# Half-width products in the delta rule's block inverse of a hybrid diffusion step

**Profiler page.** One profiled execution on the slowest core, in us unless ns is written; L12 is line 12 of the kernel. 1 busy time (PEld: TensorE's weight loads), 2 busy tenths in 40 slices (PEclk: granted clock), 3 DMA queues, 4 the chain that ended last, 5 costly groups with the idle time before them and its releaser, 6 DMA issues.

```text
span 1377.5 us, 14527 instructions
## 1 busy us (share of the span) xinstructions
PE 806.2 (59%) x5010; PEld 483.5 (35%) x5010; DVE 830.0 (60%) x2095; ACT 288.2 (21%) x706; POOL 746.4 (54%) x788
## 2 busy tenths in 40 slices
PE   4899979988968998776587055101550026500354
PEld 2857768845535686443177011000110001100010
DVE  1623327998794497775058979799308960099301
ACT  3554414541323553323001000001100010000000
POOL 0010002126467654447766667776777777777673
PEclk9999999999989999889899577555785556855687
DMA  9674456789979988899999999999999999999996
GB/s 385 248 259 184 191 221 266 272 357 363 360 299 408 349 337 342 285 374 390 407 414 408 409 409 409 409 410 404 382 409 409 409 410 409 409 409 410 410 409 256
DMA packets 120729, 492.47 MB, mean 358 GB/s; under 512 B 13393, under 2 KB 14289, under 8 KB 115665
## 3 DMA queue, kind: packets, MB, share of 16 engines
q0 software_dynamic: 111056, 404.28, 74.8%
q1 hardware_dynamic: 9600, 87.26, 16.2%
HBM read 488.86 MB, written 2.62 MB: 357 GB/s over the span
## 4 chain that ended last, share of the span: by engine, by line
PE 30%; DMA 27%; POOL 24%; issue 10%; DVE 5%; ACT 3%; SPq 0%; POOLq 0%; DVEq 0%; ACTq 0%
PE bank L1393 28%; POOL big L1009 12%; DMA big<-in_eu,consts 10%; POOL big L998 9%; DMA big<-in_ev,idx 6%; DMA big<-in_ev,rowT 5%; DMA wring<-in_wch 4%; DMA big<-in_eu,idx 2%; DVE big L2162 2%; POOL wring L1009 1%; PE bank L1413 1%; PE bank L1399 1%; POOL hT L1009 1%; POOL hT L998 1%; DMA rowT<-in_msk 1%
## 5 line engine op out<-in xcount | busy, mean ns | idle before, releaser
L2162 DVE CUSTOM_DVE_ANT_0 big<-big,hnow 128x1024 f32<-128x1024 f32 x312 | 377.7, 1220 | 201.7 <-DMA big<-in_eu,consts 183.8
L1393 PE MATMUL bank<-big,W 128*32 128x512 f32 x1256 | 240.2, 814 | 170.9 <-DMA big<-in_ev,rowT 87.1
L998 POOL DMA_INDIRECT big<-in_eu,consts x236 | 222.9, 945 | 79.0 <-issue 50.3
L1009 POOL DMA_INDIRECT big<-in_ev,rowT x196 | 190.9, 974 | 84.2 <-issue 55.9
L1399 PE MATMUL bank<-consts,tok 128*128 128x128 f32 x30 | 5.9, 312 | 286.1 <-DVE tok L2177 286.1
L1393 PEld LDWEIGHTS bank<-big,W 128*32 128x32 f32 x1256 | 51.0, 131 | 325.5 <-issue 311.1
L1393 PE MATMUL bank<-hT,wring 128*128 128x128 f32 (+1 forms) x1088 | 154.7, 306 | 14.5 <-issue 6.6
L1393 PEld LDWEIGHTS bank<-hT,wring 128*128 128x128 f32 x1088 | 146.9, 203 | 25.0 <-issue 12.3
L1393 PE MATMUL bank<-big 128*128 128x128 f32 x992 | 131.4, 281 | 18.4 <-DVE big L1952 10.3
L998 POOL DMA_INDIRECT big<-in_eu,idx x76 | 72.3, 952 | 127.8 <-DVE coef L2162 81.4
L1009 POOL DMA_INDIRECT big<-in_ev,idx x118 | 112.4, 952 | 45.0 <-issue 30.5
(11 more groups left out here) (303 smaller groups left out, 1242.6 us busy)
## 6 DMA issues: line engine op xcount, KB each, us to landing
wring<-in_wch SPq DMA_DIRECT2D x32, 2048.0 KB, 10.6
big<-in_wch SPq DMA_DIRECT2D x6, 1536.0 KB, 9.2
big<-in_eu,consts POOLq DMA_INDIRECT x236, 10.8
big<-in_ev,rowT POOLq DMA_INDIRECT x196, 8.4
tok<-in_wch SPq DMA_DIRECT2D x6, 512.0 KB, 10.3
big<-in_ev,idx POOLq DMA_INDIRECT x118, 8.9
xs<-in_x SPq DMA_DIRECT2D x1, 1536.0 KB, 6.7
out_y<-xs SPq DMA_DIRECT2D x3, 512.0 KB, 6.4
```

The costliest lines, as they stand in the source:

```text
L998: nc.gpsimd.indirect_dma_start(row(slot), None, eu, bass.IndirectOffsetOnAxis(ap=idx[t][:, n:n + 1], axis=0)).then_inc(rows_in[slot], 16)
L1009: nc.gpsimd.indirect_dma_start(row(slot), None, ev, bass.IndirectOffsetOnAxis(ap=rowT[t][:, n:n + 1], axis=0)).then_inc(rows_in[slot], 16)
L1393: return nc.tensor.matmul(out, lhsT, rhs, start=first, stop=last)
L2162: V.tensor_tensor_reduce(row(slot), row(slot), hnow[:, :], 1.0, 0.0, ALU.mult, ALU.add, coef[t % 2][:, n:n + 1]).then_inc(dot_ready, 1)
```

**Timings so far.**

- median of 3 runs: 1379.94 us (1375.57 to 1380.5)
- profiled execution: 1379.26 us, span 1377.5 us
- PE (TensorE matmul) busy: 806.2 us, 59%
- DVE (VectorE) busy: 830.0 us, 60%
- ACT (ScalarE) busy: 288.2 us, 21%
- POOL (GpSimd, issues the gathers) busy: 746.4 us, 54%
- moved by DMA: 492.47 MB, 357 GB/s over the span, 404.28 MB of it by the gathers' queue
- rate in most slices from 0.58 of the span on: 409 GB/s
- ACT copy out of PSUM, 128x512: 596 ns, mean

**Computes.**

```python
lmat = jnp.where(strict, jnp.einsum('nbhid,nbhjd->nbhij', kb, kc) * decay, 0.0)
eye = jnp.broadcast_to(jnp.eye(C, dtype=f32), lmat.shape)
tmat = lax.linalg.triangular_solve(eye + lmat, eye, left_side=True, lower=True, unit_diagonal=True)
u = jnp.einsum('nbhij,nbhjd->nbhid', tmat, vc * bc[..., None])
w = jnp.einsum('nbhij,nbhjd->nbhid', tmat, kb * jnp.exp(gcum)[..., None])
...
q = (hf @ w_pq).reshape(T, PEER_HEADS, 2, PEER_DK // 2)
...
act = jnp.einsum('td,nd->tn', hf, expert_u)
...
return (dense @ expert_v).reshape(B, S, D)
```

**Patch.** At each level above 0 only one of every two blocks of columns alters. Each product now reads just those 64 columns a head of its right operand (a strided access), and writes them packed, 64 a head, into PSUM; the mask is applied to these columns only, and the copies write only these columns of TM and TT. The other columns of PM, which hold the identity, are written by a new ScalarE copy after each level's copies, with a semaphore (`unit_ready`) on which the next level's products wait. A semaphore that two engines had shared (`modulated`) is split in two. The estimates of these steps and the scheduler's two tables are replaced (most factors of `SCALE` differ, and `EARLIER` has new entries and new amounts), so the order of steps on every engine may differ.

```diff
-SCALE = {
...
+SCALE = {
...
-EARLIER = {
...
+EARLIER = {
...
                 if lv:
-                    add(("dn_p", t, d, lv), ("PE", 0, 0.9, ("dn_p", t, d, lv), 1), ("DVE", 0.7), after=[("dn_t", t, d, lv - 1)])
+                    add(("dn_p", t, d, lv), ("PE", 0, 0.7, ("dn_p", t, d, lv), 1), ("DVE", 0.45), after=[("dn_t", t, d, lv - 1)])
...
-                add(("dn_t", t, d, lv), ("PE", 0, 1.8 if two else 0.9 if lv else 0.5, ("dn_t", t, d, lv), 2 if two else 1),
-                    ("ACT", 1.25 if 0 < lv < LEVELS - 1 else 0.65), after=[("dn_p", t, d, lv)])
+                add(("dn_t", t, d, lv), ("PE", 0, 1.35 if two else 0.7 if lv else 0.5, ("dn_t", t, d, lv), 2 if two else 1),
+                    ("ACT", 1.35 if 0 < lv < LEVELS - 1 else 1.0 if lv == 0 else 0.5), after=[("dn_p", t, d, lv)])
...
+        def blocks_of(ap, lv, odd):
+            return ap.rearrange("p (b w s) -> p w b s", w=2, s=1 << lv)[:, odd]
+        def packed(ap, lv):
+            return ap[:, 0:256].rearrange("p (b s) -> p b s", s=1 << lv)
...
 # ScalarE
             def dn_t(t, d, lv):
                 pi = PAIR_OF[t, d]
+                if lv == 0:
+                    evac(TM[pi][d], ("T", t, d, lv), t_ready, ("T", t, d, lv))
+                else:
+                    if lv < LEVELS - 1:
+                        evac(blocks_of(TM[pi][d], lv, d), ("T", t, d, lv), t_ready, ("T", t, d, lv),
+                             src=packed(ps("T", t, d, lv), lv))
+                    evac(blocks_of(TT[pi][d], lv, 1 - d), ("TT", t, d, lv), t_ready, ("TT", t, d, lv),
+                         src=packed(ps("TT", t, d, lv), lv))
                 if lv < LEVELS - 1:
-                    evac(TM[pi][d], ("T", t, d, lv), t_ready, ("T", t, d, lv))
-                if lv:
-                    evac(TT[pi][d], ("TT", t, d, lv), t_ready, ("TT", t, d, lv))
+                    n = lv + 1
+                    nc.scalar.activation(blocks_of(PM[pi][d], n, 1 - d).rearrange("p (h b) s -> p h b s", h=4),
+                                         blocks_of(ident, n, 1 - d).unsqueeze(1).to_broadcast([P, 4, 64 >> n, 1 << n]), ACT.Copy
+                                         ).then_inc(*unit_ready.next(t, d, n))
...
 # TensorE
+            def half_heads(job, l, r, lv, odd):
+                b = begin(*job)
+                for h in range(4):
+                    s = slice(h * P, (h + 1) * P)
+                    ins = mm(b[:, h * 64:h * 64 + 64], l[:, s], blocks_of(r[:, s], lv, odd))
+                end(ins, *job)
...
-                per_head(("P", t, d, lv), [(LT[pi][d], TM[pi][d])])
+                half_heads(("P", t, d, lv), LT[pi][d], TM[pi][d], lv, d)
...
+                    pe.wait_ge(*unit_ready.at(t, d, lv))
                     if lv < LEVELS - 1:
-                        per_head(("T", t, d, lv), [(TT[pi][d], PM[pi][d])])
-                    per_head(("TT", t, d, lv), [(PM[pi][d], TT[pi][d])])
+                        half_heads(("T", t, d, lv), TT[pi][d], PM[pi][d], lv, d)
+                    half_heads(("TT", t, d, lv), PM[pi][d], TT[pi][d], lv, 1 - d)
...
 # VectorE
-                V.tensor_tensor(heads(PM[pi][d]), heads(ps(*job)[:, :]), rep(level_mask(d, lv), 4), ALU.mult
+                V.tensor_tensor(blocks_of(PM[pi][d], lv, d).rearrange("p (h b) s -> p h b s", h=4),
+                                packed(ps(*job), lv).rearrange("p (h b) s -> p h b s", h=4),
+                                blocks_of(level_mask(d, lv), lv, d).unsqueeze(1).to_broadcast([P, 4, 64 >> lv, 1 << lv]), ALU.mult
                                 ).then_inc(*reads(p_ready, (t, d, lv), *job))
...
```

More of the change, by code:

```diff
@@ L161, in at @@
         return self.sem, self.counts.at.get((self.name,) + key, 1)
-SCALE = {'dn_scores': 0.8, 'channels': 1.0, 'x_turn': 0.9, 'key_score': 1.3, 'score': 0.8, 'dn_decay': 0.7, 'dn_p': 1.3, 'top_key': 0.9, 'gu': 1.1, 'chosen': 1.1, 'top_pair': 0.9, 'coef': 1.0, 'resid': 1.2, 'norm': 0.8, 'head_norm': 1.1, 'pair_sums': 1.3, 'dn_v': 0.7, 'key_norm': 1.1, 'key_scale': 1.2, 'z_gate': 1.1, 'silu': 0.8, 'c_turn': 0.9, 'dn_vb': 0.7, 'first_states': 1.3, 'v_batch': 0.8, 'mod_turn': 0.9, 'gate_in': 1.2, 'dn_done': 1.2, 'qk_turn': 0.8, 'h_load': 0.9, 'dn_kd': 0.9, 'experts': 1.0, 'o_turn': 1.0, 'expert_rows': 0.8, 'lam': 1.0, 'h_turn': 1.1, 'da_turn': 1.1, 'subkeys': 1.3, 'pads': 0.7, 'caches': 1.0, 'dn_qg': 1.2, 'fill': 1.0, 'decay': 1.3, 'dn_o': 1.2, 'modulate': 1.0, 'mod': 1.0, 'dn_s': 1.0, 'slot_gates': 1.3, 'take': 1.3, 'dn_scale': 0.9, 'dn_w': 0.9, 'diff': 1.2, 'last_norm': 1.3, 'w_out': 1.0}
@@ L166 @@
-EARLIER = {('experts', 0, 0, 0): 600.0, ('experts', 1, 0, 0): 15.0, ('experts', 1, 0, 1): 50.0, ('v_batch', 0, 0, 15): 100.0, ('dn_done', 2, 1): 100.0, ('dn_done', 1, 0): 50.0, ('coef', 1, 0): 200.0, ('qk_turn', 2): 75.0, ('dn_scores', 1, 0): 30.0, ('value', 2, 3): 100.0, ('dn_p', 1, 1, 3): 75.0, ('o_turn', 2): 400.0, ('query', 3, 1): 300.0, ('top_key', 0, 0): 300.0, ('mod', 5): 30.0, ('value', 1, 3): 30.0, ('experts', 2, 0, 1): 150.0, ('top_key', 2, 0): 400.0, ('token', 1, 2): 200.0, ('resid', 0, 1): 400.0, ('mod', 9): 15.0, ('experts', 0, 0, 1): 50.0, ('experts', 0, 1, 0): 30.0, ('query', 3, 0): 300.0, ('modulate', 1): 200.0, ('query', 1, 0): 15.0, ('dn_scores', 2, 1): 100.0, ('pads', 1): 50.0, ('score', 0, 1): 15.0, ('key_scale', 1): 30.0, ('mod', 11): 100.0, ('key_norm',): 50.0, ('h_turn', 0): 400.0, ('chosen', 0, 0, 1, 0): 75.0, ('gate', 0, 1, 1): 75.0, ('silu', 8, 0): 50.0, ('token', 0, 0): 200.0, ('token', 2, 1): 400.0, ('mod_turn', 3): 600.0, ('head_norm', 2, 1): 600.0, ('x_turn', 1, 1): 50.0, ('dn_w', 2, 0): 75.0, ('fill', 2, 0, 0): 75.0, ('token', 3, 2): 75.0, ('dot', 2, 10): 150.0, ('last_norm', 0): 75.0, ('dot', 0, 111): 300.0, ('diff', 2, 0): 30.0, ('chosen', 2, 0, 0, 1): 50.0, ('key_score', 2, 2): 300.0, ('dn_decay', 2, 1): 15.0, ('take', 2): 30.0, ('dn_v', 2, 1): 50.0, ('h_turn', 1): 75.0, ('x_turn', 1, 0): 150.0, ('mod', 2): 600.0, ('z_gate', 2): 300.0, ('channels', 11, 0): 300.0, ('dn_scale', 2, 0): 30.0, ('fill', 1, 1, 3): 400.0, ('dn_s', 2, 1): 50.0, ('key_score', 3, 2): 150.0, ('slot_gates', 1, 1): 30.0, ('slot_gates', 2, 1): 400.0, ('chosen', 0, 0, 1, 1): 30.0, ('dn_qg', 2, 1): 75.0, ('norm', 1, 1): 15.0, ('dn_t', 1, 0, 0): 15.0, ('lam',): 300.0, ('mod_turn', 0): 200.0, ('dn_s', 1, 0): 15.0, ('chosen', 2, 0, 1, 0): 75.0, ('query', 0, 1): 15.0, ('mod', 0): 15.0, ('dot', 1, 57): 300.0, ('resid', 2, 0): 400.0, ('x_turn', 0, 1): 30.0, ('dn_p', 1, 1, 0): 30.0, ('norm', 0, 2): 75.0, ('rope', 1, 0): 200.0, ('top_key', 2, 2): 400.0, ('expert_rows', 2, 0): 150.0, ('token', 3, 0): 15.0, ('slot_gates', 2, 0): 200.0, ('gate', 1, 0, 0): 75.0, ('subkeys', 0, 0): 50.0, ('top_key', 3, 1): 15.0, ('x_turn', 1, 2): 400.0, ('silu', 10, 0): 150.0, ('v_batch', 2, 1, 5): 300.0, ('h_load', 1): 50.0, ('subkeys', 3, 1): 150.0, ('modulate', 0): 100.0, ('take', 0): 75.0, ('dn_done', 2, 0): 15.0, ('subkeys', 2, 0): 200.0, ('chosen', 2, 1, 1, 1): 15.0, ('h_load', 2): 600.0, ('fill', 2, 1, 0): 75.0, ('score', 2, 0): 75.0, ('top_key', 3, 0): 150.0, ('subkeys', 1, 1): 300.0, ('subkeys', 3, 0): 30.0, ('resid', 0, 0): 100.0, ('coef', 1, 1): 75.0, ('x_turn', 0, 0): 300.0, ('dn_vb', 2, 0): 15.0, ('fill', 0, 1, 2): 200.0, ('fill', 1, 1, 2): 30.0, ('fill', 2, 0, 2): 50.0, ('c_turn', 7, 1): 100.0, ('places', 2, 1, 0): 30.0, ('expert_rows', 1, 1): 75.0, ('token', 2, 2): 30.0, ('coef', 2, 0): 30.0, ('mod', 1): 100.0, ('dn_vb', 2, 1): 15.0, ('key_score', 1, 1): 200.0, ('places', 2, 0, 0): 50.0, ('dn_qg', 2, 0): 30.0, ('top_pair', 2, 0, 1): 50.0, ('top_pair', 0, 0, 0): 50.0, ('mod_turn', 1): 400.0, ('experts', 2, 0, 0): 50.0, ('key_scale', 2): 50.0, ('gate_in',): 150.0, ('token', 0, 1): 15.0, ('dot', 2, 53): 600.0, ('dn_kd', 2, 1): 300.0, ('dot', 2, 30): 200.0, ('da_turn', 2): 15.0, ('first_states',): 100.0, ('norm', 0, 1): 150.0, ('pair_sums', 2, 1, 0): 150.0, ('dn_s', 0, 1): 150.0, ('query', 2, 2): 150.0, ('top_pair', 2, 0, 0): 50.0, ('norm', 0, 0): 15.0, ('experts', 2, 1, 1): 300.0, ('fill', 1, 1, 1): 300.0, ('dn_kd', 0, 0): 300.0, ('w_out', 2, 0): 100.0, ('head_norm', 1, 0): 15.0, ('subkeys', 1, 0): 100.0, ('places', 2, 1, 1): 15.0, ('c_turn', 8, 0): 50.0, ('dot', 1, 5): 150.0, ('last_norm', 1): 150.0, ('take', 1): 15.0, ('pair_sums', 0, 0, 0): 200.0, ('caches',): 75.0, ('chosen', 2, 1, 1, 0): 400.0, ('qk_turn', 1): 15.0, ('fill', 1, 1, 0): 100.0, ('scales', 1): 400.0, ('c_turn', 7, 0): 75.0}
@@ new lines @@
```

(17 more changed lines are left out.)

**Outcome.** The edit cost 2.8% of the run time.

The changed kernel takes 1419.2 us (1415.2 to 1422.47) against 1380.53 us: 1.0278 times as long, 95% interval 1.0258 to 1.0299. That is 39 us more where 12 us less was forecast. The bytes are the same, 492.47 MB, and so is the steady 409 GB/s of the second half. Most of what differs lies in the first 262 us.

A forecast was written before the change was run, and what follows sets the result against it. The second half was taken as bound by gathers at 409 GB/s; about 5 us gained in the prompt's pair and 10 in the sample's make 15, of which 12 reach the end: 1368 us, range 1350 to 1385.

The forecast's parts named there:

- 12 us less was forecast: Whole kernel: of 15 us gained in the prompt's and sample's pairs, 12 reach the end, giving 1368 us.
- A product of four heads goes from 1.16 to 1.0 us, 15 us less of TensorE: Six inverses, 17 products each: columns halve, weight loads of 0.97 us stay; 102 products save about 15 us of TensorE.
- The mask goes to 0.42 us and the copy to 0.38 us: Inverse levels: mask from 0.69 us, 36 times, saves 10 us of VectorE; 66 copies from 0.60 us save 14 of ScalarE.
- the identity copies give the copies' gain back: ScalarE in the inverses: 36 new identity copies use up the 14 us saved, in time that lies beside the products.
- A gain or loss ahead of the gathers reaches the end: Delta rule before the gather-bound second half: the end moves only if earlier transfers start sooner or pause less; 12 us taken.
- The strongest way to a slower end: Replaced order delays an index choice or buffer release; transfers pause again, 13 us lost, about 1387 us; slower: chance 0.15.

**Why the prediction was wrong.**

The main cause of the 39 us: with products of 64 columns TensorE's clock fell to its lower level and stayed there through the prompt's pair of inverses. The granted clock was 0.50 (1.2 GHz) from about 124 to 192 us while TensorE's rows were nearly full, against 1.00 (2.4 GHz) before, so a pair of inverses took 65.9 us instead of 38.5. With full 128-column products and all else as changed, the kernel took 1382.4 us instead of 1419.2 and the clock was 1.00; with full products in the old order it took 1375.7 us, with narrow ones in that order 1413.6. In either order the narrow products cost 37 to 38 us. With the narrow columns run twice over, so that a product again had 128 columns, the kernel took 1382.6 us. That is the plainest test: twice the work a product, 36.6 us less.

- *A product of four heads goes from 1.16 to 1.0 us, 15 us less of TensorE.* This is the step that failed. The forecast saw that the weight loads stay (0.97 us for the eight of a product), but took the rest of the time at an unchanged clock, and none of its ways to a slower end let the clock move. The clock halved, and loads and matmuls both took nearly twice as long: three products (24 matmuls) took 5.22 us narrow at 0.50, against 2.95 us full at 1.00. TensorE's total rose from 806.2 to 843.7 us instead of falling by 15.
- *The gain even at the full clock.* It was over-sized too. In a sample's pair, near 563 us, the clock was at 1.00, and the changed kernel's timeline shows three narrow products back to back, weight loads first:

```profile
563.21 2.76 PEld L1410 LDWEIGHTS bank<-big 128*128 128x128 f32 x24
563.32 2.79 PE L1410 MATMUL bank<-big 128*128 128x64 f32 x24
```

  Three full products back to back took 2.95 us, of which their loads filled 2.75. So a narrow product saves some 0.05 us at the full clock, not 0.16: the 1.16 us of the forecast was a product by itself, with the end of its last matmul. Over 102 products that is an estimated 5 us of TensorE instead of 15. A run of narrow products at the full clock throughout was not made. The Trainium skill, page "TensorE: Matmul & The Clock Gate", section "LDWEIGHTS (loading the stationary operand)", puts the time of a load on its columns alone; for 128 columns its formula gives an estimate of 107 ns. The trace agrees roughly at the full clock, with 115 to 121 ns a load, and not at 0.50, with 218 ns.
- *The mask goes to 0.42 us and the copy to 0.38 us, and the identity copies give the copies' gain back.* Right in size: 423 ns for the mask, 387 ns for a copy, 412 ns for an identity copy. With the new order, narrow masks and copies with full products took 1382.4 us against 1388.3 us with everything else as before, 6 us; in the old order they gave 3 us, at the edge of what can be told from nothing. That is what was left of the 12 us forecast.
- *A gain or loss ahead of the gathers reaches the end.* Right, with the other sign. The first gather came 38.2 us later and the span grew by 42.4 us. From the first gather to the end took 1148 to 1153 us in the five kernels with full products in the sample's pairs, and 1158 to 1161 us in the three with narrow ones, whatever had happened before the first gather.
- *The strongest way to a slower end is the replaced order, about 1387 us.* It was a real cost, but a small one: the new order alone, with products, masks and copies as before, took 1388.3 us, 10 us more. The way was another than the one forecast, an index choice or a buffer's release that stops the transfers once more: the prompt's pair started 10.9 us later, behind a weight chunk that landed at 117.2 us, and the first gather came 14.2 us later. The order was not what lowered the clock: in the old order the pair was entered at 1.00 and the clock fell to 0.50 all the same.

In steps from the kernel before to the changed one, the order costs 10 us, masks and copies give back 6, and the narrow products cost 37, together 41 us where 39 were measured. The steps lie end to end, so their sum is no check of its own; the 2 us are between two medians of the kernel before (1378.75 and 1380.53 us). Of the 37, some 27 came from the prompt's pair, since the kernel with full products in that pair alone took 1391.8 us, and some 9 from the sample's two pairs. Those share TensorE with projections and attention, and their clock dropped only in places: 24 narrow matmuls took 5.38 us at 0.50 near 372 us of the changed kernel, and 2.79 us at 1.00 near 563 us.

Of the clock the Trainium skill says, page "TensorE: Matmul & The Clock Gate", section "What's actually happening", that the lower rate is the default and activity releases it. The trace agrees on the two levels (0.50 and 1.00 in its stretches), but in 140 to 150 us of the changed kernel TensorE was busy for 10.00 (matmuls) and 9.72 (loads) of 10 us while the clock stayed at 0.50. With narrow products in the old order the clock was 1.00 up to 120 us and 0.50 from 122 us, just after 64-column products began to run back to back at 119.07 us; with full products in that order it was 1.00 all through the pair. Why it fell in these stretches of narrow products and not in the one near 563 us stays open.

**What to carry to other kernels.**

Before you halve the columns of a chain of small matmuls, look at the weight loads beside them: if the loads already fill the time, fewer columns win next to nothing (here 0.05 us of 0.98 a product), and they can cost the clock. Read the granted clock and the matmul count of a stretch, not its busy share: 10 of 10 us busy was 91 matmuls in one kernel and 48 in the other. Test the parts of a change alone: the narrow masks and copies were worth 3 to 6 us, and hid in a change that lost 39.

**What was not expected of the hardware.**

- TensorE stayed at 0.50 from about 124 to 192 us with its matmul and weight-load rows nearly full (10.00 and 9.72 of 10 us in 140 to 150 us). It was back at 0.95 in 192 to 194 us and at 1.00 from 194 us, when 128-column products had taken the place of the last narrow ones.
- A weight load slows with the clock as much as a matmul does: 218 ns at 0.50 (5.24 us for 24) against 115 ns at 1.00 (2.75 us for 24).
- A right operand read in strides, in blocks of 2 to 64 columns, cost nothing visible: 24 matmuls of 128 columns took 2.94 us strided and 2.95 us plain, and the two kernels 1382.6 and 1382.4 us.
